# HGRN2/S5 decoder step: spreading modulation products over the recurrence, and moving GpSimd's arguments and masked rows to VectorE and ScalarE

## What was changed

The modulation pairs of units 0 to 11 are put at units 0, 2, 4, 6, 8, 10, 12, 14, 15, 16, 17, and one ahead of the output projection; each is turned in a following unit. VectorE computes the arguments of the decay three units ahead, in place of GpSimd, and ScalarE copies the value rows with a scale of 0 or 1 for each sequence. In the second prompt tile the levels 4 and 1 use another pair of banks. The reciprocals of the early norms are cut into parts. Two modulation pairs of layer 1 move from the S5 outputs behind the GLU.

```diff
--- before.py
+++ after.py
@@ -284,7 +284,8 @@
         s_mod2 = s_fin + 34
-        s_glu = s_mod2 + n_mod[2]
+        s_glu = s_mod2 + n_mod[2] - 4
+        s_mod3 = s_glu + 8
 
...
@@ -364,14 +365,16 @@
         o_part = {2: 0, 0: 1, 1: 3}
+        level_bank = {u: 6 if units[u][0] == 1 and units[u][1] in (4, 1) else 2 for u in masked}
 
...
         pairs0, pairs1, pairs2 = range(0, 4), range(4, 16), range(16, 24)
-        mod_at = {u: q for u, q in enumerate(pairs1)}
-        turn_at = {u: q for u, q in zip(free_units[1:], pairs1)}
+        mod_at = {u: q for u, q in zip((0, 2, 4, 6, 8, 10, 12, 14, 15, 16, 17), pairs1)}
+        turn_at = {min(f for f in free_units if f > u): q for u, q in mod_at.items()}
+        assert len(turn_at) == len(mod_at) == len(pairs1) - 1
         early = {12: (slice(0, P), 4), 13: (slice(NP, T), 8)}
...
@@ -463,7 +466,7 @@
             load(kept_late[:, 0:2048], prep[:, 0:2048], "ld_kept")
-            for j in range(2 * 8):
+            for j in range(n_mod[2] - 4):
                 put(s_mod2 + j, ada[:, KT:2 * KT, 2048 + j * 256:2048 + j * 256 + 256])
...
@@ -473,6 +476,8 @@
                 put(s_glu + j, gw[:, :, at:at + 256])
+            for j in range(4):
+                put(s_mod3 + j, ada[:, KT:2 * KT, 5 * D + j * 256:5 * D + j * 256 + 256])
 
...
@@ -513,6 +518,7 @@
                         sp.wait_ge(sem("h_ready"), 4 * KT)
+                        sp.wait_ge(sem("mod_rows_psum"), 24)
                     load_slab(j, 0)
...
@@ -562,7 +568,7 @@
                 n = q * 2 + half
-                n = mixed[q, half] if q in pairs1 else n + (s_mod0 if q in pairs0 else s_mod2 - 32)
+                n = mixed[q, half] if q in pairs1 else n + (s_mod0 if q in pairs0 else s_mod2 - 32 if q < 22 else s_mod3 - 44)
                 if half == 0 and q:
...
@@ -722,13 +728,15 @@
                 if u in masked and masked.index(u):
-                    pe.wait_ge(sem("level_read"), masked.index(u))
+                    pe.wait_ge(sem("level_read"), masked.index(u) - (i == 1 and L < 8))
+                    if level_bank[u] == 6:
+                        pe.wait_ge(sem("o_root"), len(early))
                 for h in range(H):
...
                         at = h * n
-                        last = pe.matmul(PS[0:n, 2 + at // 512, at % 512:at % 512 + n], keys, queries, start=True,
+                        last = pe.matmul(PS[0:n, level_bank[u] + at // 512, at % 512:at % 512 + n], keys, queries, start=True,
                                          stop=True, skip_group_check=True)
...
@@ -815,6 +823,10 @@
 
+            mod_rows(pairs1[-1], 0, 5)
+            mod_rows(pairs1[-1], 1, 5)
+            take_bank4("mod_ready", len(pairs0) + len(pairs1))
+            mod_turn(pairs1[-1], 4)
             pe.wait_ge(sem("o_root"), 4)
...
@@ -1001,15 +1013,11 @@
             rows5(21)
-            rows5(22)
             turn5(20)
...
             outputs(2)
-            rows5(23)
-            turn5(22)
-            turn5(23)
             outputs(3)
-            pe.wait_ge(sem("mod_ready"), 24)
+            pe.wait_ge(sem("mod_ready"), 22)
 
...
@@ -1045,6 +1053,10 @@
             add_square(KT - 1, 7)
+            for q in (22, 23):
+                mod_rows(q, 0, 3)
+                mod_rows(q, 1, 3)
+            mod_turn(22, 0)
 
...
@@ -1059,6 +1071,7 @@
 
+            pe.wait_ge(sem("mod_ready"), 23)
             g = 0
...
@@ -1078,6 +1091,7 @@
 
+            mod_turn(23, 7)
             pe.wait_ge(sem("chosen"), 1)
...
@@ -1102,6 +1116,7 @@
             pe.wait_ge(sem("htok_read"), 6)
+            pe.wait_ge(sem("mod_ready"), 24)
             g = 0
...
@@ -1350,6 +1365,17 @@
                         decay(ekq[decayed.index(v) % 4][:, :, 0:TOK[units[v][0]]])
+                if u + 1 in sample_at:
+                    h = sample_at[u + 1]
+                    if h == 0:
+                        act.wait_ge(sem("hv_ready"), H)
+                        act.wait_ge(sem("kt_psum"), 2 * TT)
+                    if h >= 2:
+                        act.wait_ge(sem("state0_psum"), h - 1)
+                    for b in range(NB):
+                        last = A(vmasks[h % 2][0:64, b, :], hv[0:64, 2, h * P:(h + 1) * P], ACT.Copy,
+                                 scale=const[0:64, C_SAMPLE + b:C_SAMPLE + b + 1])
+                    last.then_inc(sem("vmask_ready"), 1)
                 if u - 1 in early:
...
@@ -1385,6 +1411,7 @@
                   bias=epst[:, 0:1], scale=1.0 / P).then_inc(sem("o_root"), 1)
+            mod_copy(pairs1[-1], 5)
             for dt in range(KT):
...
@@ -1497,10 +1524,8 @@
             mod_copy(21, 6)
-            mod_copy(22, 6)
             gelus(0)
             gelus(1)
-            mod_copy(23, 6)
             gelus(2)
...
@@ -1529,7 +1554,9 @@
             rooted(7)
+            mod_copy(22, 3)
             shifted(layer_mod(1, 3))
+            mod_copy(23, 3)
 
...
@@ -1869,6 +1896,23 @@
                     tt(kend, kend, hk, ALU.mult).then_inc(sem("kend_ready"), 1)
+            def args(u):
+
+                i, L = units[u]
+                n = TOK[i]
+                b = decayed.index(u)
+                if b >= 4:
+                    dve.wait_ge(sem("keys_used"), decayed[b - 4] + 1)
+                e, x = (ap.rearrange("p h (b w) -> p h b w", w=2 * L) for ap in
+                        (ekq[b % 4][:, :, 0:n], hb[:, :, i * P:i * P + n]))
+                middle = bc(x[:, :, :, L - 1], 3, L)
+                tt(e[:, :, :, 0:L], middle, x[:, :, :, 0:L], ALU.subtract)
+                tt(e[:, :, :, L:], x[:, :, :, L:], middle, ALU.subtract).then_inc(sem("args_ready"), 1)
+
+            dve.wait_ge(sem("hin_psum"), 4 * H)
+            for u in range(3):
+                args(u)
+
             g = 0
...
@@ -1894,7 +1938,8 @@
                 dve.wait_ge(sem("keys_used"), u + 1)
-                src = PS[0:n, 2:2 + H * n // 512, :].rearrange("p c x -> p (c x)").rearrange("p (h t) -> p h t", h=H)
+                at = level_bank[u]
+                src = PS[0:n, at:at + H * n // 512, :].rearrange("p c x -> p (c x)").rearrange("p (h t) -> p h t", h=H)
                 mask = bc(const[0:n, C_ID:C_ID + n] if L == 0 else lmask[0:n, LEVELS.index(L) - 3, 0:n], 1, H)
...
@@ -1904,6 +1949,9 @@
 
+            pair_of = lambda e, m, w: (e, slice(w * m, w * m + w))
+            root_parts = {14: [pair_of(0, 0, 2)], 15: [pair_of(0, 1, 2)], 16: [pair_of(0, 2, 2)], 17: [pair_of(0, 3, 2)],
+                          18: [pair_of(1, 0, 4)], 19: [pair_of(1, 1, 4)]}
             for u, (i, L) in enumerate(units):
...
@@ -1912,6 +1960,8 @@
                     dve.wait_ge(sem("level_read"), masked.index(u - 1) + 1)
+                if u + 3 < len(units) and units[u + 3][1]:
+                    args(u + 3)
                 if u in sample_at:
...
@@ -1923,10 +1973,10 @@
                     mod_bias(turn_at[u], 4)
-                if u - 2 in early:
-                    cols, group = early[u - 2]
-                    dve.wait_ge(sem("o_root"), list(early).index(u - 2) + 1)
-                    V.reciprocal(hf[:, :, cols], hf[:, :, cols])
+                for e, heads in root_parts.get(u, ()):
+                    cols = list(early.values())[e][0]
+                    dve.wait_ge(sem("o_root"), e + 1)
+                    V.reciprocal(hf[:, heads, cols], hf[:, heads, cols])
                 if u + 1 != unit_end[i]:
...
@@ -1955,6 +2005,8 @@
             for dt in range(KT):
+                if dt == 2:
+                    mod_bias(pairs1[-1], 4)
                 dve.wait_ge(sem("hout_psum"), dt + 1)
...
@@ -2133,8 +2185,6 @@
             y_out(2)
-            bias5(22)
-            bias5(23)
 
...
@@ -2173,6 +2223,7 @@
             norm((vecs[:, 24:32], layer_mod(1, 4)), layer_mod(1, 3))
+            mod_bias(22, 0)
 
...
@@ -2197,6 +2248,7 @@
             tt(rm[:, 4, :], rm[:, 2, :], rm[:, 0, :], ALU.subtract).then_inc(sem("second_less_first"), 1)
+            mod_bias(23, 7)
             dve.wait_ge(sem("router_psum"), 3)
...
@@ -2358,33 +2410,6 @@
 
-            pool.wait_ge(sem("b_ready"), 1)
-            pool.wait_ge(sem("zeros"), 2)
-            pool.wait_ge(sem("hin_psum"), 3 * H + 4)
-            for u, (i, L) in enumerate(units):
-                n = TOK[i]
-                if L:
-                    b = decayed.index(u)
-                    if b == 2:
-                        pool.wait_ge(sem("hin_psum"), 4 * H)
-                    if b >= 4:
-                        pool.wait_ge(sem("keys_used"), decayed[b - 4] + 1)
-
-                    e, x = (ap.rearrange("p h (b w) -> p h b w", w=2 * L) for ap in
-                            (ekq[b % 4][:, :, 0:n], hb[:, :, i * P:i * P + n]))
-                    middle = bc(x[:, :, :, L - 1], 3, L)
-                    tt(e[:, :, :, 0:L], middle, x[:, :, :, 0:L], ALU.subtract)
-                    tt(e[:, :, :, L:], x[:, :, :, L:], middle, ALU.subtract).then_inc(sem("args_ready"), 1)
-                if u in sample_at:
```

(9 more changed lines are left out.)

## The computation

```python
def _modulation(c, w, b):
    m = jax.nn.silu(c) @ w + b
    return jnp.split(m[:, None, :], 6, axis=-1)
...
    def step(state, inp):                      # _gla_chunk_scan
        qi, ki, vi, gi = inp
        b = jnp.cumsum(gi, axis=2)
        o_inter = jnp.einsum('bhtd,bhde->bhte', qi * jnp.exp(b), state)
        diff = b[:, :, :, None, :] - b[:, :, None, :, :]
        decay = jnp.exp(jnp.where(causal, diff, -jnp.inf))
        scores = jnp.einsum('bhtd,bhsd,bhtsd->bhts', qi, ki, decay)
        o = o_inter + jnp.einsum('bhts,bhse->bhte', scores, vi)
        b_last = b[:, :, -1:, :]
        new_state = (jnp.exp(b_last[:, :, 0, :])[..., None] * state
                     + jnp.einsum('bhsd,bhse->bhde', ki * jnp.exp(b_last - b), vi))
        return new_state, o
...
    for layer in range(DEPTH):
        sh1, sc1, g1, sh2, sc2, g2 = _modulation(c, ada_w[layer], ada_b[layer])
        h = _rmsnorm(x, norm_w[layer, 0]) * (1.0 + sc1) + sh1
        m = hgrn2_mixer(h) if layer % 2 == 0 else s5_mixer(h)
        x = x + g1 * m
        h = _rmsnorm(x, norm_w[layer, 1]) * (1.0 + sc2) + sh2
        x = x + g2 * (swiglu(h) if layer % 2 == 0 else moe_swiglu(h))
```

## Baseline

| | |
|---|---|
| time, median of 3 (lowest, highest) | 1656.08 us (1653.59, 1660.33) |
| profiled execution: time, span | 1648.3 us, 1646.4 us |
| granted TensorE clock, mean of the span | 0.947 of full speed |
| busy: PE, DVE, ACT, POOL | 1505.1, 1201.8, 876.3, 116.9 us |
| PE busy, DVE busy, clock in 240 to 280 us | 30.62 and 27.63 of 40 us, 0.88 |
| PE busy, DVE busy, clock in 280 to 320 us | 23.60 and 24.75 of 40 us, 0.82 |

### One profiled run, no edit

One profiled execution on the slowest core, in us unless ns is written; L12 is line 12 of the kernel. 1 busy time (PEld: TensorE's weight loads), 2 busy tenths in 40 slices (PEclk: granted clock), 3 DMA queues, 4 the chain that ended last, 5 costly groups with the idle time before them and its releaser, 6 DMA issues.

```text
span 1646.4 us, 25663 instructions
## 1 busy us (share of the span) xinstructions
PE 1505.1 (91%) x10121; PEld 1235.4 (75%) x10121; DVE 1201.8 (73%) x1333; ACT 876.3 (53%) x877; POOL 116.9 (7%) x84
## 2 busy tenths in 40 slices
PE   6999798588999998888769999999999999999993
PEld 4999565456999997668757777777777777777772
DVE  5865366555887774664449897997888898888886
ACT  4665211313434334124267687867867786776772
POOL 0001243100000000000010000000000000000040
PEclk8999878898999999789969999999999999999997
DMA  9757756019844433565159999999999999999992
GB/s 328 168 192 234 252 183 205 22 65 340 310 154 154 154 126 118 184 214 201 78 195 344 371 393 345 388 352 376 385 359 400 351 382 354 383 376 362 399 363 88
DMA packets 230264, 438.32 MB, mean 266 GB/s; under 512 B 18837, under 2 KB 151718, under 8 KB 229800
## 3 DMA queue, kind: packets, MB, share of 16 engines
q1 hardware_dynamic: 213238, 404.71, 69.0%
q10 hardware_dynamic: 14226, 20.22, 3.5%
q0 software_dynamic: 2720, 12.26, 2.2%
HBM read 411.13 MB, written 26.02 MB: 266 GB/s over the span
## 4 chain that ended last, share of the span: by engine, by line
issue 46%; PE 36%; DVE 7%; DMA 4%; ACT 4%; POOL 3%; SPq 0%; POOLq 0%; ACTq 0%; DVEq 0%
PE PS L878 12%; PE PS L640 5%; DVE arena L1639 3%; PE PS L1040 3%; PE PS L828 2%; DMA ring<-in_ada_w 2%; POOL arena L2397 2%; PE PS L571 2%; PE PS L731 1%; PE PS L952 1%; PE PS L535 1%; DMA ring<-in_ffn_w_in 1%; PE PS L746 1%; PE PS L583 1%; PE PS L608 1%
## 5 line engine op out<-in xcount | busy, mean ns | idle before, releaser
L1133 PE MATMUL PS<-exact 128*112 128x512 f32 x2240 | 677.4, 383 | 6.6 <-DVE exact L1639 6.6
L1133 PEld LDWEIGHTS PS<-exact 128*112 128x112 f32 x2240 | 384.7, 175 | 117.3 <-issue 7.0
L1639 DVE TENSOR_TENSOR ringr<-ring,exact 128x2048 fp32r<-128x2048 f32 (+3 forms) x196 | 337.5, 1743 | 60.1 <-ACT exact L1401 37.2
L1639 DVE TENSOR_TENSOR xringr<-xring,exact 128x2048 fp32r<-128x2048 f32 (+1 forms) x160 | 342.0, 2178 | 40.8 <-ACT exact L1566 40.5
L1566 ACT ACTIVATE exact<-xring 128x2048 fp32r<-128x2048 f32 (+1 forms) x160 | 282.5, 1837 | 10.3 <-PE PS L1133 7.3
L1133 PE MATMUL PS<-xringr,exact 128*112 128x512 f32 (+1 forms) x640 | 244.7, 382 | 0.0
L1566 ACT ACTIVATE exact<-ring 128x2048 fp32r<-128x2048 f32 (+2 forms) x128 | 214.9, 1710 | 41.8 <-PE PS L1133 38.3
L1133 PE MATMUL PS<-ringr,exact 128*112 128x512 f32 x480 | 181.9, 379 | 0.0
L1639 DVE TENSOR_TENSOR arena<-arena 128x512 f32<-128x512 f32 (+11 forms) x183 | 127.5, 731 | 31.4 <-PE PS L801 19.0
L1401 ACT ACTIVATE exact<-ring 128x1024 fp32r<-128x1024 f32 (+1 forms) x68 | 70.5, 1038 | 133.1 <-PE PS L878 112.7
L1133 PEld LDWEIGHTS PS<-xringr,exact 128*112 128x112 f32 x640 | 112.1, 175 | 31.8
(11 more groups left out here) (287 smaller groups left out, 1806.0 us busy)
## 6 DMA issues: line engine op xcount, KB each, us to landing
xring<-in_moe_w_in SPq DMA_DIRECT2D x80, 1024.0 KB, 7.5
ring<-in_ada_w SPq DMA_DIRECT2D x48, 1024.0 KB, 6.9
ring<-in_moe_w_in SPq DMA_DIRECT2D x48, 1024.0 KB, 8.0
xring<-in_moe_w_out SPq DMA_DIRECT2D x48, 1024.0 KB, 7.1
ring<-in_moe_w_out SPq DMA_DIRECT2D x32, 1024.0 KB, 7.5
xring<-in_moe_w_in SPq DMA_DIRECT2D x32, 768.0 KB, 4.6
ring<-in_moe_w_in SPq DMA_DIRECT2D x32, 768.0 KB, 5.6
ring<-in_ffn_w_in SPq DMA_DIRECT2D x22, 1024.0 KB, 5.5
```

Of the source, the lines that this page charges most:

```text
L1133: last = pe.matmul(out, a[x], w[y], start=first and m == 0, stop=end and m == 2)
L1639: return V.tensor_tensor(out, a, b, op)
```

## Expected

Between 170 and 345 us no engine bounds the recurrence, a serial chain waiting for weights, then alternating between TensorE and VectorE. Terms: 11+6+3+5+5-4-2-2-1 = 21 us saved, so 1635 us, range 1614 to 1650.

## On the chip

The edit saved 1.3% of the run time.

The kernel after takes 1633.34 us (median of 4, 1632.58 to 1635.38) beside 1654.84 us for the kernel before in the same rounds (1649.98 to 1660.33): a ratio of 0.9869, 95% interval 0.984 to 0.9897. The forecast of 1635 us holds, and so does its range. The profiled execution of before (1648.3 us) was one of its quicker ones, so the two spans, 1646.4 and 1632.0 us, differ by 14.4 us where the medians differ by 21.5.

The account below looks back on a forecast made before the run.

Parts of the forecast that it names:

- GpSimd's collisions: In the recurrence, a VectorE step of 1.23 us took 7.45 beside GpSimd; taking GpSimd out saves the chain 6 us.
- VectorE's added steps: Two argument steps in each of 17 units, about 20 us of work mostly inside TensorE waits; charged 4 us.
- The three argument pairs ahead of the first unit: VectorE's argument steps now before the recurrence's first unit; charged 2 us.
- Spreading the pairs over the recurrence: Modulation products moved to later units: 11 us from weight waits, 5 from units 4 to 11, less 2.
- early weight waits: Two weight arrivals hold the chain 7.13 and 8.45 us; pairs starting in units 0 to 3 become two, saving 11 us.
- emptier units 4 to 11: Fewer modulation pairs in these recurrence units give back about 5 us of TensorE time.
- late pairs: Modulation pairs put at units 14 to 17, with two level banks, cost about 2 us.
- The cut reciprocals: Splitting the reciprocal takes 3.26 us off the recurrence's chain, 3 in the sum.
- the second pair of banks: Two level banks, named with the pairs at units 14 to 17 that cost about 2 us; no saving claimed.
- The S5 pairs: Two modulation pairs leave the S5 outputs, worth 5 us, and fill the next norm's wait, costing 1.
- The way to slower: Emptier units lower the granted clock, and VectorE's 20 us plus ScalarE's copies land on the chain: about 1672 us; slower 0.05.
- ScalarE's copies: Eight small copies for each head should hide; in the slower case some 17 us, estimated from 0.6 us activations.

## Review

### Why the total was right and its terms were not

The recurrence runs in 20 units, each one level of one token tile: 0 to 3 belong to the sample tokens, 4 to 11 to the first prompt tile, 12 to 19 to the second. The main cause of the 21.5 us is VectorE, freed in two ways of about 10 us each. GpSimd no longer works beside it: with that move alone the kernel before went from 1653.55 to 1643.3 us. And its reciprocals, cut into pieces, together with a second pair of banks, no longer hold up TensorE's products: with both put back the kernel after went from 1633.34 to 1643.6 us. Moving the modulation products, which the prediction credited most, gave nothing measurable in the recurrence. Undone one at a time from the kernel after (1633.34 us), the parts cost: GpSimd's work put back 8.9 us (1642.22), banks and reciprocals put back 10.3 us (1643.6), the two modulation pairs of layer 1 put back between the S5 outputs 3.3 us (1636.63), the recurrence's pairs put back -1.7 us (1631.64, inside its spread). The sum is 20.8 us. Built up from the kernel before the picture is the same: 10.3 us for GpSimd's move, 11.7 more with banks, reciprocals and S5 pairs (1643.3 to 1631.64), and nothing for the spread pairs on top (1633.34).

1. *GpSimd's collisions, predicted 6 us less 4 and 2 for VectorE's added steps: zero net. Measured: 9 to 10 us, from both sides.* With only this move, the kernel before went from 1653.55 to 1643.3 us. The step that failed is its sizing: it took one collision, 1.23 us grown to 7.45, for all of them, and charged VectorE's new steps to the chain. Yet over units 4 to 11 every kind of step with two SBUF operands ran long (2336 ns each where 1220 is its own time, 1273 where 686 is), so without GpSimd VectorE did 12 more half-size steps (128x512) and was busy for 40.65 us in place of 50.44. Those units fell from 68.6 to 60.1 us. The three argument pairs ahead of the first unit, charged 2 us, did not delay it: its product started at 176.04 us before and at 175.86 after. That it is contention is shown by a kernel in which GpSimd worked for nobody: 1651.89 us, with the half-size steps at 1197 ns again. The large steps (128x1024) with one operand in PSUM took 1221 ns in all of these kernels. The arguments and the masked rows were not moved apart, so how the gain splits between them stays open.

   The Trainium skill, "SBUF — State Buffer", section "Who interferes with whom", says that "A DVE instruction with two SBUF inputs contends with a GpSimd instruction that reads SBUF", and that one with at most one SBUF input, outside VectorE's modes that use two ports, does not. The trace agrees on both: 686 to 1197 ns, and 1221 ns unchanged.

2. *Spreading the pairs over the recurrence, predicted 11 us from early weight waits, 5 us from emptier units 4 to 11, less 2 for late pairs: 14 us. Measured: none.* The first step held: unit 0 to unit 4 took 30.1 us, and 40.4 with the pairs back. The other two failed. Emptier units were no shorter (60.1 against 60.4 us), and by the trace the clock took the difference: a mean of 0.78 of full speed granted with TensorE busy for 48 us, and 0.92 with the pairs back and TensorE busy for 54; a level's sixteen matmuls took up to 3.75 us in place of 2.05. This is read from one execution of each kernel; no run changed the clock alone. And the late pairs, those at units 14 to 17, cost 8.9 us in the second prompt tile (50.7 against 41.8 us), not 2, and 1.8 more before the output projection. Four pairs in consecutive units, of 2 MB each, met a ring of two pairs, so that the chain of the kernel after runs through a weight transfer of 8.07 us from 295.8 us on; TensorE stood idle for weights there for 2.8 us, and the rest of the 8.9 us was not taken apart. The wait moved from the sample tile to the second prompt tile.

3. *The cut reciprocals, predicted 3.26 us, and the second pair of banks, to which the prediction gave no saving. Measured: about 10 us for the two together.* The direction was right and the size was not: the prediction counted the one reciprocal that stood on the chain, and named the banks only beside the cost of the late pairs. With both put back, the whole reciprocals took 6.54 and 3.34 us on VectorE, and TensorE's product of unit 16 started 12.5 us after that of unit 15, against 4.6 us with pieces of 1.75 us and a second pair of banks. By the trace it is both: the first reciprocal delayed the unit's keys; once these were there (at about 299.1 us, an estimate) the product waited until 305.95 us for VectorE to read unit 15 out of the one pair of banks, and that read stood behind the second reciprocal. The second prompt tile shows the size: with GpSimd's work moved and the modulation pairs in their old units it took 51.2 us with whole reciprocals and one pair of banks, and 41.8 with pieces and two (one execution each). The two parts were not run apart.

4. *The S5 pairs, predicted 5 us less 1. Measured: 3.3 us, with intervals that touch.* The pairs leave the S5 outputs, and part of it is paid back behind the GLU, where the weights of the moved pairs hold the chain for 5.44 us.

5. *The way to slower* (the clock falls, and the moved work lands on the chain) was half real. The clock did fall, from a mean of 0.86 to 0.78 over units 4 to 11. But VectorE's added work was paid for by its own steps growing shorter, and ScalarE's copies, 19 us more busy time over the span, are not on the chain of units 4 to 11. (The prediction's 17 us for them does not follow from its 0.6 us a step: 64 copies would make 38.)

So 1635 us came from errors that cancelled: 14 us too much for the pairs, and some 16 us too little for GpSimd's collisions and for the reciprocals with the banks. That the total came within 2 us was luck.

### What to carry to other kernels

Compare the mean time of one shape of VectorE step, beside GpSimd work and away from it, before pricing a move from GpSimd to VectorE: where steps with two SBUF operands run at twice their own time, VectorE can take over the work and be less busy than it was. When loads are spread to remove a wait, follow the ring to its end: here the same bytes, bunched later, waited there. When a long step stands ahead of the read of a buffer, look at who waits for that buffer: a reciprocal of 3.34 us kept TensorE from a pair of banks. And do not count TensorE work that leaves a unit as time saved: here the granted clock fell with it (0.92 to 0.78), and the units took 60 us either way.

### What the runs showed of the hardware

- One VectorE step was held up for longer than one GpSimd instruction: in the kernel before, a step of 1.23 us took 7.45 us, 6.2 us over its own time, while GpSimd ran eight instructions in 9.23 us, 1.15 us each. The Trainium skill, "SBUF — State Buffer", section "SBUF: two separate sides", speaks of a lock held for the whole instruction of the one that starts first; here the one that waited did so through several. GpSimd's spans are rough in this profile, so this is read from VectorE's.
- GpSimd steps with a semaphore between them (the idle work) lengthened VectorE's half-size steps by 0.51 us each on average, and the large ones less (1220 to 1457 ns) than the steps without a semaphore between them in the kernel before (2336 ns). How many of VectorE's steps ran beside GpSimd was not the same in the two, so the pacing is not shown to be the cause.
- Reciprocals on VectorE, float32: 128x1024 took 6.54 us, 128x512 3.34 us and 128x256 1.75 us, beside 1.22 us for a two-operand step of 128x1024.
